# A two-block transformer kernel: value sums of cross-attention in the other PSUM set, raw queries and keys copied out by ScalarE

## The diff under test

- Even mixer: ScalarE squares each bank of raw queries or keys, then copies the bank to `q_raw` or `k_raw`, and the copy frees the bank. VectorE scales the copy in place, SBUF to SBUF, and the turns wait for that (`raw_scaled`).
- Cross-attention, TensorE's order: scores 0 and 1, query columns, first half of the values, scores 2, turn 0, half of scores 3, second half of the values, other half of scores 3, turn 1, mix 0. The value sums stand in two `aux` banks.
- `columns`: the sums, their halves and the Newton products stay in columns 16 to 31 of the `aux` bank; only a copy of the halves and the result are in SBUF, and the bank is freed at the end.

```diff
@@ -430,8 +430,9 @@
     in_even, in_pool = sem("in_even"), sem("in_pool")
     in_x_again = sem("in_x_again")
     in_mem = [sem(f"in_mem{n}") for n in range(2)]
-    g_scaled = sem("g_scaled")
+    g_scaled, raw_scaled = sem("g_scaled"), sem("raw_scaled")
     sums_inverted, probs_scaled = sem("sums_inverted"), sem("probs_scaled")
+    values_ready = sem("values_ready")
 
     DOWN = [(0, 8), (8, 15), (15, 22)]
     assert DOWN[-1][1] == FT
@@ -831,7 +832,7 @@
         token_blocks(a_hi, a_lo, TT, name="q", inside=gmlps)
 
         def head_transposes(name, raw):
-            acc_result((name, TT - 1))
+            pe.wait_ge(raw_scaled, 1 if name == "q" else 2)
             for i in range(PAIRS):
                 transposes((name, i), [raw[:, t, i * P:(i + 1) * P] for t in range(TT)])
 
@@ -926,11 +927,11 @@
                     for t in range(TT):
                         last = nc.tensor.matmul(bank[:, 8 + t:9 + t], sumsq[:, t * P:(t + 1) * P], ones[:, 0:1],
                                                 start=True, stop=True)
-                last.then_inc(aux_ready, 1)
-
-            def scores_of(h):
+                last.then_inc(aux_ready, 1 if first == 0 else 3)
+
+            def scores_of(h, parts=(0, 1)):
                 acc_result((("query", layer, h // 2), h % 2))
-                for j in range(2):
+                for j in parts:
                     bank = open_acc(("cross", layer, h, j))
                     scores[0] += 1
                     for e in range(2):
@@ -948,7 +949,7 @@
             def mix(h):
                 aux_result(("turned", layer, h, 1))
                 if h == 0:
-                    acc_result((("value", layer), 1))
+                    aux_result(("value", layer, 1))
                 hs = slice(h * P, (h + 1) * P)
                 bank = open_aux(("mixed", layer, h))
                 for m in range(2):
@@ -964,11 +965,32 @@
             aux_result(("key", layer, 1))
             scores_of(0)
             scores_of(1)
-            token_blocks(m_hi, m_lo, 2, name=("value", layer), between=lambda: query_columns(2))
+            query_columns(2)
+            value_banks = [open_aux(("value", layer, m)) for m in range(2)]
+
+            def values(b):
+                wh, wl = block_in(4, 512)
+                for m in range(2):
+                    ms = slice(m * P, (m + 1) * P)
+                    for k in range(4):
+                        if m == 0 and k == 2:
+                            second_half()
+                        last = exact(value_banks[m], m_hi[:, 4 * b + k, ms], m_lo[:, 4 * b + k, ms], wh[:, k, :], wl[:, k, :],
+                                     b == 0 and k == 0, b == 1 and k == 3)
+                    if b == 1:
+                        last.then_inc(values_ready, 1)
+                return last
+
+            values(0).then_inc(w_passed, 1)
+            block_done(0)
+            scores_of(2)
             turn(0)
-            scores_of(2)
+            scores_of(3, (0,))
+            values(1)
+            scores_of(3, (1,))
+            block_outs.append(scores[0])
+            scores[0] = 0
             turn(1)
-            scores_of(3)
             mix(0)
             turn(2)
             mix(1)
@@ -1449,13 +1471,13 @@
 
             return ap.rearrange("p (h d) -> p h d", h=HEADS)
 
+        scaled = Count(raw_scaled)
+
         def normalized_heads(raw, first, end):
 
             scr = [row_small[:, 32 * i:32 * (i + 1)] for i in range(4)]
             row_sums, mult, half, square = scr
-            banks = []
             for t in range(first, end):
-                banks.append(take_acc())
                 acted()
                 step(V.tensor_reduce(row_sums[:, 8 * t:8 * t + 8], by_head(tmp[t][:, :]), axis=AX.X, op=ALU.add))
             cs = slice(8 * first, 8 * end)
@@ -1464,9 +1486,13 @@
                                         eps_of[:, first:end].rearrange("p (t one) -> p t one", one=1)
                                         .to_broadcast([P, end - first, HEADS]), ALU.mult, ALU.add))
             root(mult[:, cs], row_sums[:, cs], 1, (half[:, cs], square[:, cs]), psum=False, eps=0.0)
-            for t, bank in zip(range(first, end), banks):
+            n_acc[0] += end - first
+            acc_done.next(end - first)
+            dve.wait_ge(acc_free, acc_read.next(end - first))
+            for t in range(first, end):
                 scale = mult[:, 8 * t:8 * t + 8].rearrange("p (h one) -> p h one", one=1).to_broadcast([P, HEADS, HD])
-                free_acc(V.tensor_tensor(by_head(raw[:, t, :]), by_head(bank), scale, ALU.mult))
+                ins = V.tensor_tensor(by_head(raw[:, t, :]), by_head(raw[:, t, :]), scale, ALU.mult)
+            (signal_with if end == TT else lambda ins, _: step(ins))(ins, scaled)
 
         def heads_low(hi, lo, gain):
 
@@ -1585,20 +1611,28 @@
 
             def columns(first):
                 bank = take_aux()
+                eps, half, cs = small[:, 72:76], small[:, 40:48], slice(4 * first, 4 * first + 8)
                 if first == 0:
-                    step(V.tensor_scalar(small[:, 72:76], bank[:, 8:12], EPS / D, EPS * EPS, ALU.mult, ALU.add))
-                cs = slice(4 * first, 4 * first + 8)
-                sums = small[:, 112:128][:, cs]
-                free_aux(V.scalar_tensor_tensor(sums.rearrange("p (h t) -> p h t", h=2),
-                                                bank[:, 0:8].rearrange("p (h t) -> p h t", h=2), 1.0 / XD,
-                                                small[:, 72:76].rearrange("p (one t) -> p one t", one=1)
-                                                .to_broadcast([P, 2, TT]), ALU.mult, ALU.add), again=True)
-                root(rq[:, cs], sums, 1, (small[:, 40:48], small[:, 48:56]), psum=False, eps=0.0)
+                    step(V.tensor_scalar(eps, bank[:, 8:12], 0.5 * EPS / D, 0.5 * EPS * EPS, ALU.mult, ALU.add))
+                by_head = lambda ap: ap.rearrange("p (h t) -> p h t", h=2)
+                half_p, t, y = bank[:, 16:24], bank[:, 24:32], rq[:, cs]
+                step(V.scalar_tensor_tensor(by_head(half_p), by_head(bank[:, 0:8]), 0.5 / XD,
+                                            eps.rearrange("p (one t) -> p one t", one=1).to_broadcast([P, 2, TT]),
+                                            ALU.mult, ALU.add))
+                V.tensor_copy(half, half_p)
+                step(V.tensor_scalar(y.bitcast(I32), half_p.bitcast(I32), -0.5, float(0x5F3759DF - (1 << 22) - (1 << 31)),
+                                     ALU.mult, ALU.add))
+                for n_step in range(3):
+                    step(V.tensor_tensor(t, y, y, ALU.mult))
+                    step(V.tensor_tensor(t, t, half, ALU.mult))
+                    ins = V.scalar_tensor_tensor(y, t, 1.5, y, ALU.subtract, ALU.mult)
+                    (free_aux if n_step == 2 else step)(ins)
+                settle()
 
             exp_done = {}
 
-            def scores_of(h):
-                for j in range(2):
+            def scores_of(h, parts=(0, 1)):
+                for j in parts:
                     i = (2 * h + j) % 4
                     bank = take_acc()
                     most, shift = small[:, 128 + 2 * i:130 + 2 * i], small[:, 88 + 2 * i:90 + 2 * i]
@@ -1616,8 +1650,20 @@
                     bank = take_aux()
                     acted()
                     js = slice(j * M, (j + 1) * M)
-                    free_aux(V.tensor_tensor(xpt_lo[h % 2][:, :, js], bank.rearrange("p (m q) -> p m q", m=2),
-                                             xpt_hi[h % 2][:, :, js].bitcast(F32), ALU.subtract))
+                    ins = V.tensor_tensor(xpt_lo[h % 2][:, :, js], bank.rearrange("p (m q) -> p m q", m=2),
+                                          xpt_hi[h % 2][:, :, js].bitcast(F32), ALU.subtract)
+                    step(ins) if h == 0 else free_aux(ins)
+
+            def value_low(m):
+                acted()
+                ins = V.scalar_tensor_tensor(xv_lo[:, m, :], value_banks[m], small[:, 20 + m:21 + m],
+                                             xv_hi[:, m, :].bitcast(F32), ALU.mult, ALU.subtract)
+                if m == 0:
+                    free_aux(ins)
+                else:
+                    ins.then_inc(aux_free, 3)
+                    aux_read.next(3)
+                    newest[0] = aux_read
 
             def mixed_low(h):
                 bank = take_aux()
@@ -1629,17 +1675,16 @@
             scores_of(0)
             scores_of(1)
             inverse(0)
+            columns(2)
+            value_banks = [take_aux() for _ in range(2)]
             inverse(1)
-            columns(2)
-            for m in range(2):
-                bank = take_acc()
-                acted()
-                free_acc(V.scalar_tensor_tensor(xv_lo[:, m, :], bank, small[:, 20 + m:21 + m], xv_hi[:, m, :].bitcast(F32),
-                                                ALU.mult, ALU.subtract))
             scores_of(2)
-            scores_of(3)
```

(31 more changed lines are left out.)

## The program it belongs to

```python
def even_mixer(h, w_in, b_f, g_v, w_s, b_s, g_qn, g_kn, w_out):
    z = h @ w_in
    ...
    q = rms_norm(q, g_qn)          # q, k: (1, 512, 8 heads, 64)
    k = rms_norm(k, g_kn)
    y_a = chunk_gmlp(u, v, g_v, w_s, b_s)
    y_b = forgetting_attention(q, k, vv, log_f).astype(h.dtype)
    return jnp.concatenate([y_a, y_b], axis=-1) @ w_out

def memory_cross_attention(h, m, w_q, w_kv, w_o, g_qn, g_kn):
    B, S, _ = h.shape
    M = m.shape[1]                 # 256; XA_HEADS = 4, XA_HEAD_DIM = 128, XA_WIDTH = 512
    q = rms_norm((h @ w_q).reshape(B, S, XA_HEADS, XA_HEAD_DIM), g_qn)
    kv = m @ w_kv
    k = rms_norm(kv[..., :XA_WIDTH].reshape(B, M, XA_HEADS, XA_HEAD_DIM), g_kn)
    v = kv[..., XA_WIDTH:].reshape(B, M, XA_HEADS, XA_HEAD_DIM)
    logits = jnp.einsum('bshd,bmhd->bhsm', q, k).astype(jnp.float32) / np.sqrt(XA_HEAD_DIM)
    p = jax.nn.softmax(logits, axis=-1).astype(v.dtype)
    o = jnp.einsum('bhsm,bmhd->bshd', p, v).reshape(B, S, XA_WIDTH)
    return o @ w_o
```

## Baseline

| | before |
|---|---|
| median of 3 runs | 2016.24 us |
| lowest and highest | 2015.15 and 2017.19 us |
| profiled execution, own time | 2016.88 us |
| its span in the profile | 2015.1 us |
| mean granted TensorE clock | 0.981 of full |
| PE busy | 1925.5 us (96%) |
| DVE, ACT, POOL busy | 969.8, 699.3, 911.9 us |

### Its profile

The page is one execution under the profiler, slowest core; times in us unless marked ns, Lnnn a source line. Parts: engine busy times, 40 slices in busy tenths (PEclk is TensorE's granted clock), DMA queues, the critical chain, the costliest instruction groups (busy, mean ns, idle before and its releaser), DMA issues.

```text
span 2015.1 us, 23041 instructions
## 1 busy us (share of the span) xinstructions
PE 1925.5 (96%) x8775; PEld 1579.0 (78%) x8775; DVE 969.8 (48%) x1271; ACT 699.3 (35%) x1028; POOL 911.9 (45%) x410
## 2 busy tenths in 40 slices
PE   7899779999999998899989999999999899999999
PEld 5677668888888887678868888888788778888887
DVE  6765683544431136555565454311865564544301
ACT  4444333323223344454453233222225443332211
POOL 3464333444444443463534444444535435544442
PEclk9999899999999999899999999999999999999999
DMA  4232012332322322202313323223233223233222
GB/s 157 76 101 82 0 63 84 105 96 91 104 84 89 113 81 84 75 9 84 105 63 105 99 88 104 86 92 112 92 107 109 99 63 103 84 104 96 84 97 78
DMA packets 165064, 178.91 MB, mean 89 GB/s; under 512 B 4584, under 2 KB 152544, under 8 KB 164737
## 3 DMA queue, kind: packets, MB, share of 16 engines
q1 hardware_dynamic: 161996, 172.08, 26.5%
q10 hardware_dynamic: 2997, 5.84, 0.9%
HBM read 175.82 MB, written 2.10 MB: 88 GB/s over the span
## 4 chain that ended last, share of the span: by engine, by line
PE 27%; issue 20%; POOL 9%; DVE 3%; ACT 1%; POOLq 0%; DVEq 0%
POOL w_lo L2191 9%; PE acc L522 8%; PE acc L524 8%; PE acc L523 8%; PE aux L597 1%; PE acc L870 0%; PE aux L522 0%; PE aux L523 0%; PE aux L524 0%; DVE a_lo L1118 0%; PE aux L923 0%; DVE x L1139 0%; PE acc L877 0%; ACT a_hi L1773 0%; DVE small L1098 0%
## 5 line engine op out<-in xcount | busy, mean ns | idle before, releaser
L2191 POOL TENSOR_TENSOR w_lo<-w_raw,w_hi 128x1024 fp32r<-128x1024 f32 x326 | 802.6, 2483 | 988.4 <-ACT w_hi L1751 988.4
L522 PE MATMUL acc<-a_hi,w_hi 128*128 128x512 f32 (+1 forms) x1480 | 583.0, 394 | 2.9 <-DVE a_lo L1118 1.4
L523 PE MATMUL acc<-a_lo,w_hi 128*128 128x512 f32 (+1 forms) x1480 | 577.9, 390 | 0.0
L524 PE MATMUL acc<-a_hi,w_lo 128*128 128x512 f32 (+1 forms) x1480 | 577.6, 390 | 0.0
L1751 ACT ACTIVATE w_hi<-w_raw 128x1024 fp32r<-128x1024 f32 x326 | 327.0, 1051 | 490.3 <-PE acc L524 464.4
L522 PEld LDWEIGHTS acc<-a_hi,w_hi 128*128 128x128 f32 (+1 forms) x1480 | 278.1, 188 | 72.2 <-issue 9.2
L524 PEld LDWEIGHTS acc<-a_hi,w_lo 128*128 128x128 f32 (+1 forms) x1480 | 278.1, 188 | 59.6
L523 PEld LDWEIGHTS acc<-a_lo,w_hi 128*128 128x128 f32 (+1 forms) x1480 | 278.2, 188 | 58.8 <-issue 1.4
L522 PE MATMUL acc<-h_hi,w_hi 128*128 128x512 f32 x528 | 205.8, 390 | 0.0
L524 PE MATMUL acc<-h_hi,w_lo 128*128 128x512 f32 x528 | 205.4, 389 | 0.0
L523 PE MATMUL acc<-h_lo,w_hi 128*128 128x512 f32 x528 | 205.4, 389 | 0.0
(11 more groups left out here) (401 smaller groups left out, 2419.2 us busy)
## 6 DMA issues: line engine op xcount, KB each, us to landing
w_raw<-in_w_gate SPq DMA_DIRECT2D x22, 1024.0 KB, 5.1
w_raw<-in_w_up SPq DMA_DIRECT2D x22, 1024.0 KB, 5.2
w_raw<-in_w_down SPq DMA_DIRECT2D x16, 896.0 KB, 5.0
w_raw<-in_hy_w_in SPq DMA_DIRECT2D x12, 1024.0 KB, 4.9
w_raw<-in_ffn_w_gate SPq DMA_DIRECT2D x11, 1024.0 KB, 5.1
w_raw<-in_ffn_w_up SPq DMA_DIRECT2D x11, 1024.0 KB, 5.1
w_raw<-in_e_w_in SPq DMA_DIRECT2D x10, 1024.0 KB, 5.0
w_raw<-in_xa_wkv SPq DMA_DIRECT2D x8, 1024.0 KB, 5.1
```

The lines of the kernel that those rows point to most:

```text
L522: nc.tensor.matmul(o, l_hi, r_hi, start=start, stop=False)
L523: nc.tensor.matmul(o, l_hi, r_lo, start=False, stop=False)
L524: return nc.tensor.matmul(o, l_lo, r_hi, start=False, stop=stop)
L2191: nc.gpsimd.tensor_tensor(w_lo[s][:, half], w_raw[s][:, half], w_hi[s][:, half].bitcast(F32), ALU.subtract)\
```

## Timing with the edit

The kernel needs nearly the same time, 0.36% less.

| | before | after |
|---|---|---|
| median of 6 runs each | 2015.97 us | 2008.59 us |
| lowest and highest | 2015.15, 2017.29 us | 2007.10, 2010.26 us |
| span of the profiled execution | 2015.1 us | 2005.3 us |
| mean granted TensorE clock | 0.981 | 0.979 |
| PE busy | 1925.5 us | 1922.9 us |

The ratio of after to before is 0.9964 (95% interval 0.9953 to 0.9976): 7.4 us less, where 19 were forecast. The profiled execution is the quickest of the six.

A forecast was written before the change was run, and what follows sets the result against it. The prediction took TensorE, 96% busy, to bound the kernel. Queries and keys were to bring 8 us and the cross-attentions 11 us, 19 us in sum, so 1997 us, between 1989 and 2007.

The forecast's parts named there:

- cross-attention part: Both cross-attentions: of 8.0 us per layer about 5.5 come back, 11 us in all.
- root steps of 2.31 us become 0.17 us: Query roots in cross-attention: steps that took 2.31 us should take about 0.17 us, as when GpSimd rests.
- The wait that was put in the wrong place: Cross-attention: mix(0) waits for values finished late, two copies and two differences (2 x 0.69 + 2 x 0.75 us), partly covered.
- 2.5 of 8.0 us a layer: Cross-attention: of 8.0 us per layer about 5.5 come back, the rest lost to late values and late exponentials.
- the old gap of 4.3 us: Cross-attention, between scores and mix: TensorE stood 4.3 us; half of the value product, about 5.5 us, now lies there.
- the 1.5 us a layer: Each cross-attention: speed lost to the low clock behind the stops, 4 x 0.38 = 1.5 us, that can come back.
- Queries and keys: Even mixer: copies free banks early, so the next block's stop should vanish; 8 us stay of 11.8.
- 11.8 us of stops and slow clock: Even mixer: stops of 3.8 us on q_raw and 3.6 on k_raw, plus 4.4 us of lost clock speed.
- gave back a third: Even mixer: scaling from SBUF can be held by GpSimd and turns wait, so a third of 11.8 us is lost.

## Looking back

### Why the prediction was too high on the gain

**The main cause.** The change made the kernel 7.4 us faster where 19 were forecast, because its cross-attention part, forecast at 11 us, was worth nothing: alone it took 2016.25 us against 2016.31. Its stops of TensorE were exchanged for others as long: before, 8.6 + 2.5 + 1.9 = 13.0 us in the two layers, after it 11.0 + 1.6 = 12.6, most of it a new stop of 5.5 us in each layer, before the turns of head 1 (TensorE's transposes of its probabilities). The turns take banks of the four-bank `aux` ring, two of which the value sums now hold, so they wait until VectorE has made `xv_lo`, the remainder of the values, which frees these banks one by one. In the kernel with the change TensorE is through with scores and values at 1004.15 - 5.51 = 998.6 us; the first turn starts at 1004.15, behind the first of the two remainders, and the second remainder is made at 1003.25 + 1.41 = 1004.7. Its timeline shows why:

```profile
984.01 1.89 POOL L2302 TENSOR_TENSOR xp<-xp,small 128x1024 f32<-128x1024 f32 x1 [14.97 <-DVE small L1646]
...
984.45 1.49 DVE L1626 TENSOR_TENSOR aux<-small 128x8 f32<-128x8 f32 x1
...
985.86 4.76 POOL L2241 TENSOR_TENSOR w_lo<-w_raw,w_hi 128x1024 fp32r<-128x1024 f32 x2
985.97 0.17 DVE L1627 TENSOR_TENSOR aux<-aux,small 128x8 f32<-128x8 f32 x1
...
986.38 1.91 DVE L1626 TENSOR_TENSOR aux<-small 128x8 f32<-128x8 f32 x1
...
988.73 1.92 DVE L1626 TENSOR_TENSOR aux<-small 128x8 f32<-128x8 f32 x1
...
991.57 0.69 DVE L1639 TENSOR_REDUCE small<-acc 128x2 f32<-128x512 f32 x1
991.61 1.89 POOL L2302 TENSOR_TENSOR xp<-xp,small 128x1024 f32<-128x1024 f32 x1 [0.99 <-DVE small L1646]
...
992.29 1.23 DVE L1640 TENSOR_TENSOR small<-small 128x2 f32<-128x2 f32 x1
...
994.28 1.59 DVE L1640 TENSOR_TENSOR small<-small 128x2 f32<-128x2 f32 x1
...
999.50 1.89 POOL L2302 TENSOR_TENSOR xp<-xp,small 128x1024 f32<-128x1024 f32 x1 [1.28 <-DVE small L1646]
...
1000.18 1.23 DVE L1640 TENSOR_TENSOR small<-small 128x2 f32<-128x2 f32 x1
...
1001.44 0.56 ACT L2153 ACTIVATE xp<-acc,small 128x256 f32<-128x256 f32 x1 [3.35 <-DVE small L1640]
...
1002.54 1.26 ACT L2188 ACTIVATE xv_hi<-aux,small 128x512 fp32r<-128x512 f32 x2
1003.25 1.41 DVE L1659 SCALAR_TENSOR_TENSOR xv_lo<-aux,small,xv_hi 128x512 fp32r<-128x512 f32 x2 [1.85 <-ACT xv_hi L2188]
1004.15 1.94 PE L598 MATMUL aux<-const_a_sb,xp 128*128 128x128 f32 x8 [5.51 <-DVE xv_lo L1659]
```

The first turn waits for the bank and not for its data: GpSimd had scaled the probabilities of head 1 by 991.61 + 1.89 = 993.5 us.

Two things stand in series. First, VectorE comes late to the maxima of head 2 (L1639 at 991.57), because three squares of eight columns took 1.49, 1.91 and 1.92 us while GpSimd ran; the first ended with the GpSimd product beside it (985.94 and 985.90 us), the second (988.29) half way through the next pair of such products (985.86 to 990.62) and the third (990.65) at its end, so what a step loses is what is left of the product that it meets. The shifts (L1640, products of two SBUF columns that ScalarE's exponentials need) take 1.23, 1.59 and again 1.23 us the same way. Second, the values, summed up by 998, are listed behind the exponentials of head 3's first half on ScalarE and behind its maxima on VectorE, which are late by the first cause; ScalarE stands 3.35 us for a shift before it may turn to the values. Taking either away brings most of the forecast gain: with the root products changed so that none reads two SBUF operands the kernel took 1996.79 us, with the values listed first 2000.03, against 2008.14 with the copies of queries and keys alone on the same chip. By the traces 8.3 and 7.5 us of these differences lie in the two cross-attentions, of the 11 forecast for them; the rest lies in stretches with the same code. Taking both away took 2000.43 us, so they are two links of one chain and not two costs to be added.

**The term that failed: root steps of 2.31 us become 0.17 us.** The query roots are taken by small VectorE steps of eight columns, of which the longest took 2.31 us beside GpSimd in the kernel before. The prediction took their move to PSUM columns as the end of such holds. The products with the half do read PSUM, and all twelve took 0.17 us. The squares still read `y` twice from SBUF and only write PSUM, and six of the twelve, those that met GpSimd at work, were held. With the roots put back to SBUF the kernel took 2009.68 us, 0.9964 of the kernel before, the same ratio as with the change: the move as written did nearly nothing. Forming (half x y) x y in place of (y x y) x half, with half in PSUM, is the same count of products and none was held. The Trainium skill, page "SBUF — State Buffer", section "Who interferes with whom", states that a VectorE instruction with two SBUF inputs contends with a GpSimd instruction that reads SBUF, while one with at most one SBUF input, outside the two-port modes, does not. The trace agrees: 1.49 to 1.92 us for the squares beside GpSimd's products, 0.17 us for their neighbours in the same stretch.

**The wait that was put in the wrong place.** The prediction had the late values stop mix 0 (the first product of probabilities and values), and took their evacuation as lying partly under scores and turns. They stop the turns of head 1 already, by the bank and not by the data, so that the turns could cover nothing; the stop was 5.5 us where 2.5 of 8.0 us a layer were set aside for all that the new order might cost. That half of the value product would fill the old gap of 4.3 us was right, but the gap was only moved behind it. What came of the clock was as forecast in kind: it was 0.54 of full in the 4 us behind the new stop, so the 1.5 us a layer that were to come back did not.

**Queries and keys: 8 us forecast, 8.7 us measured with this part alone, by another way.** The forecast took 11.8 us of stops and slow clock, and gave back a third because scaling SBUF to SBUF would be held by GpSimd. It was not: two scalings took 1.30 us, as they did from PSUM (1.29), and TensorE had no stop and a clock of 1.00 from 780 to 820 us. That says nothing on whether such a scaling can be held, as none of the four pairs met GpSimd at work; the first falls between two of its products:

```profile
776.77 4.76 POOL L2241 TENSOR_TENSOR w_lo<-w_raw,w_hi 128x1024 fp32r<-128x1024 f32 x2 [6.52 <-ACT w_hi L1796]
...
784.95 1.30 DVE L1494 TENSOR_TENSOR q_raw<-q_raw,row_small 128x512 f32<-128x512 f32 x2
...
788.56 4.75 POOL L2241 TENSOR_TENSOR w_lo<-w_raw,w_hi 128x1024 fp32r<-128x1024 f32 x2 [7.03 <-ACT w_hi L1796]
```

The other three pairs start at 795.26, 809.22 and 818.80 us and end within 1.3 us, in GpSimd's pauses from 793.31 to 802.08, from 806.85 to 812.09 and from 816.84 to 824.75. So this term's size came out near by luck: the loss that it names did not occur and another of about the size did. From the first gated product of the mixer to the first mixing product of self-attention the kernel took 870.5 - 765.7 = 104.8 us before and 857.2 - 764.6 = 92.6 us after, 12.2 less. What was given back went later, in self-attention, and goes with the clock. Three windows of 10, 10 and 14 us at the same place of the work show it, before and then with the change:

```profile
876.00:886.00 10.00, 8.88 (x77) 7.34 (x73) 6.87 (x15) 6.35 (x21) 7.13 (x6) 1.00 0.01 2
886.00:896.00 10.00, 8.30 (x67) 6.78 (x65) 6.14 (x12) 5.79 (x15) 5.84 (x8) 1.00 0.00 0
896.00:910.00 14.00, 13.63 (x98) 12.56 (x97) 3.10 (x6) 2.45 (x5) 2.95 (x2) 1.00 0.01 1
```

```profile
863.80:873.80 10.00, 8.88 (x76) 7.60 (x75) 6.39 (x14) 6.13 (x20) 8.22 (x8) 1.00 0.01 2
873.80:883.80 10.00, 8.30 (x57) 6.77 (x56) 6.40 (x12) 5.78 (x15) 5.85 (x6) 0.88 0.00 0
883.80:898.00 14.20, 13.83 (x96) 12.76 (x95) 2.83 (x5) 2.45 (x5) 1.82 (x2) 0.97 0.00 1
```

TensorE is as busy as before in the second window (8.30 us) and yet granted 0.88 instead of 1.00; that and the 0.97 behind it are about 10 x 0.12 + 14.2 x 0.03 = 1.6 us. Of the 12.2 us 10.7 are left at the output projection. With the copies alone the two windows at this place were granted 0.87 and 0.86, and only 9.2 us were left. Three of the six kernels with the copies kept 10.7 us and three 9.2. Why the clock fell there, behind the same work, no run settles.

**What stays open.** The full change measured 7.4 us and its copies of queries and keys alone 8.7, each beside its own runs of the kernel before; in the traces the two cross-attentions together are 2.5 us longer with the full change than before (506.0 - 503.9 and 464.0 - 463.6), while the run of that part alone lost nothing. Its cost lies between 0 and 2.5 us; the 2.8 us by which the unchanged early part of these kernels spreads do not let it be told closer. The shifts of 1.23 to 1.59 us were not shortened by themselves. The 1996.79 us with the root products from PSUM are close to the 1997 forecast in part by chance, as 4.3 us of what sets this kernel's trace apart from that with the copies alone lie in stretches with the same code.

### What to carry to other kernels

Look at the inputs of each small VectorE step that runs beside GpSimd: products of two SBUF operands were held (1.49 to 1.92 us) and those with one PSUM input were not (0.17 us), and sending only the output to PSUM freed none. Steps with one input were held too where they went from SBUF to SBUF (1.77 and 2.32 us). In this kernel the product could be regrouped so that each step has a PSUM input. Look also at what the neighbour engine does at that very time: four pairs of scalings from SBUF to SBUF ran unheld in its pauses. When sums move to another ring of banks, ask who opens banks there next and where their evacuation stands in every engine's list, as the stop moves to that point. A gap in TensorE that is ended by a long chain on other engines is closed by shortening the chain, and not by work put in front of it; and two cures of one chain are worth one.

### What was not expected of the hardware

- Beside GpSimd a product of 8 columns on VectorE took 174 ns with one PSUM input, and up to 1916 ns with two SBUF inputs and its output in PSUM.
- A held step ended with the GpSimd product beside it: 985.94 and 985.90 us, 993.52 and 993.50, 1001.41 and 1001.39.
- The same stretch of self-attention with the same busy time of TensorE (8.30 of 10 us) was granted 1.00, 0.88 and 0.87 of its clock in three kernels whose code in this stretch is the same.
- Eight kernels with the same code up to some 764 us of their span reach that point between 763.5 and 766.3 us, in one profiled execution each; whether the kernel or the execution makes the difference is not shown.
